# W_out of a hybrid mixer as three fp32r products, with its weights split on the chip

## Chip, cores and metric

One NeuronCore of a Trainium2 chip runs the whole kernel. The metric is the device time of one execution in microseconds (us). The engines are named as in the profile: PE (TensorE), DVE (VectorE), ACT (ScalarE), POOL (GpSimd) and SP (SyncE), whose queue issues most DMAs.

## What is computed

The input is 2048 tokens of 1024 values, all f32. There is one layer:

```python
h = layer_norm(x, ln_in_g, ln_in_b)
z = h @ w_in                                    # 1024 x 2176, columns shared by three mixers
y_a = a_gate_b * causal_conv(a_gate_c * a_val, width 3)            # 384 channels
v   = causal_conv(b_val * sigmoid(b_gate), width 31) + conv_b_b    # 384 channels
y_b = silu(layer_norm(v))
y_c = multiscale_pool(p_in) * pool_scale        # 256 channels, windows 2, 4, 8, 16
h = layer_norm(2**0.25 * h + concat(y_a, y_b, y_c) @ w_out, ...)   # w_out is 1024 x 1024
h = layer_norm(2**0.25 * h + grouped_moe(h, router(h)), ...)       # 32 experts, top 2 of one group
```

## The kernel before

All five engines have a program of their own, written out by hand, and semaphores join them. Tokens go in four chunks of 512 (`NC = 4`); a chunk has four row tiles of 128 tokens (`TPC = 4`). In the mixer part data lies with channels on partitions and tokens along the free dimension.

**Projection** (`projection`, L527 to L529). W_in has 17 tiles of 128 columns (`NZ`). Each is split once, in chunk 0, into a high fp32r part (ACT, L750) and a low part (POOL, L1401), and stored to DRAM; later chunks load the split tiles into a ring of three buffers (`wsp`, `RING`). A z tile is 8 k steps of three products, high x high, high x low and low x high, into one of two PSUM banks. ACT copies it out.

**Convolution and pooling** (`conv_b`, L1028 to L1035; `conv_a`, L1047 to L1053; `pool_windows`). DVE runs the 31 taps of mixer B in PSUM, one operation of 512 columns for each tap and each of three channel tiles, then the taps of mixer A and the pool windows. Mixer B's norm over channels takes two small products on PE (`channel_mean`, `channel_variance`) and an inverse root on DVE, three Newton steps on 128 x 512 values (`rsqrt`, L339 to L344).

**Mixing** (`mix_half`, L563). W_out lies whole in SBUF in f32. For each row tile and each half of 512 output columns PE makes eight f32 products with `yT`, the mixed channels, as the stationary operand. DVE adds the residual and takes statistics (L1109, L1111), ACT normalises (L787), POOL scales and shifts (L1395, L1397).

The programs are offset: PE projects chunk c, then mixes chunk c-1, and between the parts of the mixing it transposes the input of chunk c+1 (L508), which ACT and DVE split into `hT_hi` and `hT_lo` (L779, L1014). DVE's share of the taps of chunk c between those steps is written out in `TAPS_EARLY` and `TAPS_MIX`. Routing of chunk c-2 (`route_transposes`, L585; `route_logits`, L594) lies between the z tiles of chunk c. `MEAN_AT`, `VAR_AT` and `NORM_AT` name the z tiles behind which small steps stand.

After the last chunk comes a tail: mixing of chunk 3, routing, lists of tokens for each expert written by indirect DMAs (L1443), and a first addition of rows of zeros (L1466) by the code that later adds expert results. The expert part has 46 blocks of 128 rows in three fp32r products, from 802.3 us to about 1660 us, and the final norm.

## Time and profile before

| | before |
|---|---|
| median of 3 runs | 1742.35 us (1740.71 to 1742.67) |
| profiled execution | 1742.08 us, span 1740.1 us |
| PE busy | 1547.7 us (89%) |
| PE weight loads busy | 1172.2 us (67%) |
| DVE busy | 1240.1 us (71%) |
| ACT busy | 763.3 us (44%) |
| POOL busy | 660.8 us (38%) |
| mean granted PE clock | 0.948 of 2.4 GHz |
| HBM read, written | 323.13 MB, 78.71 MB |

Busy time counts from the first to the last instruction of the core, the span; some 2 us of the execution lie around it. Matmuls are pipelined: one of 128x128x512 in fp32r is shown as 389 ns long, so its pace is read from the starts. A busy share over the whole span is a mean over parts with different limits.

### The profile page before, as it was taken

What the parts mean: (1) busy time and instruction counts of PE and PEld (TensorE: products, weight loads), DVE (VectorE), ACT (ScalarE), POOL (GpSimd) and SP (SyncE); (2) the same over time, 40 slices, a digit from 0 to 9 for tenths busy, and PEclk for the clock granted to TensorE, in tenths of its full rate; (3) what the DMA queues carried; (4) which work ended last, traced back from release to release, by engine and by line L of the source; (5) the groups of instructions that cost most, each with busy time, mean ns of one, the idle gap of its engine ahead of it and who ended that gap; (6) DMA issues with size and microseconds to landing.
All of it is one profiled execution on the core that took longest, in us unless ns stands there. A gap on an engine that the chain in (4) does not pass through costs nothing.

```text
span 1740.1 us, 22590 instructions
## 1 busy us (share of the span) xinstructions
PE 1547.7 (89%) x6600; PEld 1172.2 (67%) x6601; DVE 1240.1 (71%) x1838; ACT 763.3 (44%) x832; POOL 660.8 (38%) x439
## 2 busy tenths in 40 slices
PE   3998999999999998825999999999999999999920
PEld 3777765886588554424878778877878878877810
DVE  4799587998768987545659556588354486588958
ACT  3321211221221021133668666688355577687823
POOL 3560312131210131464437335463334355463515
PEclk9999999999999998857999999999999999999965
DMA  7977551753076321117789956799656687799964
GB/s 276 381 285 302 208 183 49 258 202 145 25 252 208 145 87 59 44 54 254 252 278 350 349 193 231 255 363 378 219 193 204 206 290 268 266 364 378 361 244 180
DMA packets 132554, 401.87 MB, mean 231 GB/s; under 512 B 9600, under 2 KB 11136, under 8 KB 123792
## 3 DMA queue, kind: packets, MB, share of 16 engines
q1 hardware_dynamic: 110688, 325.22, 50.4%
q0 software_dynamic: 14880, 50.44, 11.8%
q10 hardware_dynamic: 6944, 25.69, 3.7%
q8 instruction: 22, 0.36, 0.1%
q14 instruction: 20, 0.16, 0.0%
HBM read 323.13 MB, written 78.71 MB: 231 GB/s over the span
## 4 chain that ended last, share of the span: by engine, by line
PE 73%; DVE 10%; DMA 8%; issue 3%; POOL 2%; ACT 1%; ACTq 0%; DVEq 0%; POOLq 0%; SPq 0%
PE bank L563 12%; PE bank L669 8%; PE bank L667 8%; PE bank L668 8%; PE bank L527 6%; PE bank L529 6%; PE bank L528 6%; PE bank L704 5%; PE bank L705 4%; PE bank L709 4%; DMA piece<-in_w_down 2%; DVE w_lo L1284 2%; PE bank L594 2%; PE bank L691 1%; DMA piece<-in_w_gate 1%
## 5 line engine op out<-in xcount | busy, mean ns | idle before, releaser
L1284 DVE TENSOR_TENSOR w_lo<-piece,w_hi 128x2048 fp32r<-128x2048 f32 x192 | 426.0, 2286 | 9.0 <-DMA token_lists<-entry_s,slot_i 7.2
L900 ACT ACTIVATE w_hi<-piece 128x2048 fp32r<-128x2048 f32 x192 | 361.6, 1912 | 20.7 <-DMA piece<-in_w_down 13.9
L667 PE MATMUL bank<-w_hi,xT_hi 128*128 128x512 f32 x736 | 287.2, 390 | 2.1 <-DVE xT_lo L1288 2.1
L669 PE MATMUL bank<-w_hi,xT_lo 128*128 128x512 f32 x736 | 287.3, 390 | 0.0
L668 PE MATMUL bank<-w_lo,xT_hi 128*128 128x512 f32 x736 | 287.0, 390 | 0.0
L563 PE MATMUL bank<-wout,yT 128*128 128x512 f32 x512 | 229.2, 607 | 3.8 <-DVE res L1109 3.8
L1031 DVE SCALAR_TENSOR_TENSOR bank<-vbuf,par,bank 128x512 f32<-128x512 f32 x348 | 231.6, 750 | 0.1
L527 PE MATMUL bank<-hT_hi,wsp 128*128 128x512 f32 x544 | 217.4, 400 | 5.2 <-DMA wsp<-w_in_split 4.1
L529 PE MATMUL bank<-hT_hi,wsp 128*128 128x512 f32 x544 | 212.8, 391 | 0.0
L528 PE MATMUL bank<-hT_lo,wsp 128*128 128x512 f32 x544 | 212.7, 391 | 0.0
L563 PEld LDWEIGHTS bank<-wout,yT 128*128 128x128 f32 x512 | 98.9, 195 | 124.7 <-issue 119.2
L1466 POOL DMA_INDIRECT row_sums<-ysb,idx_s x49 | 133.2, 2718 | 84.1 <-ACT ysb L913 78.4
L1295 DVE TENSOR_TENSOR hh<-bank,sig 128x512 f32<-128x512 f32 x46 | 31.7, 689 | 180.8 <-ACT sig L919 180.8
L667 PEld LDWEIGHTS bank<-w_hi,xT_hi 128*128 128x128 f32 x736 | 138.7, 188 | 31.3 <-issue 2.5
L669 PEld LDWEIGHTS bank<-w_hi,xT_lo 128*128 128x128 f32 x736 | 138.6, 188 | 28.9
L668 PEld LDWEIGHTS bank<-w_lo,xT_hi 128*128 128x128 f32 x736 | 138.6, 188 | 28.9
L704 PE MATMUL bank<-w_hi,hhT_hi 128*128 128x512 f32 x368 | 148.4, 403 | 10.1 <-ACT hhT_hi L928 9.9
L705 PE MATMUL bank<-w_lo,hhT_hi 128*128 128x512 f32 x368 | 145.0, 394 | 0.0
L1460 POOL COPY idx_g<-idx_all 128x4 int32 x46 | 10.0, 217 | 322.7 <-PE bank L663 311.8
L527 PEld LDWEIGHTS bank<-hT_hi,wsp 128*128 128x128 f32 x544 | 102.7, 189 | 28.6 <-DMA wsp<-w_in_split 4.4
L528 PEld LDWEIGHTS bank<-hT_lo,wsp 128*128 128x128 f32 x544 | 102.8, 189 | 22.7 <-issue 1.9
L529 PEld LDWEIGHTS bank<-hT_hi,wsp 128*128 128x128 f32 x544 | 102.7, 189 | 21.7
(186 smaller groups left out, 2169.4 us busy)
## 6 DMA issues: line engine op xcount, KB each, us to landing
piece<-in_w_gate SPq DMA_DIRECT2D x64, 1024.0 KB, 8.4
piece<-in_w_up SPq DMA_DIRECT2D x64, 1024.0 KB, 11.2
piece<-in_w_down SPq DMA_DIRECT2D x64, 1024.0 KB, 12.7
wsp<-w_in_split SPq DMA_DIRECT2D x51, 1024.0 KB, 5.4
w_in_split<-wsp SPq DMA_DIRECT2D x17, 1024.0 KB, 5.7
res<-in_w_in SPq DMA_DIRECT2D x17, 512.0 KB, 8.5
xin<-in_x SPq DMA_DIRECT2D x16, 512.0 KB, 6.0
h_scratch<-xin ACTq DMA_DIRECT2D x16, 512.0 KB, 6.8
```

Of the source, the lines that this page charges most:

```text
L527: T.matmul(bank, hi[:, k, :], hT_hi[:, k, :], start=(k == 0), stop=False)
L528: T.matmul(bank, hi[:, k, :], hT_lo[:, k, :], start=False, stop=False)
L529: last = T.matmul(bank, lo[:, k, :], hT_hi[:, k, :], start=False, stop=(k == KD - 1))
L563: last = T.matmul(bank[:], yT[:, k, i * P:(i + 1) * P], wout[:, k, half * 512:(half + 1) * 512], start=(k == 0), stop=(k == KD - 1))
L667: T.matmul(bank, lhs_hi, rhs_hi, start=start, stop=False)
L668: T.matmul(bank, lhs_hi, rhs_lo, start=False, stop=False)
L669: return T.matmul(bank, lhs_lo, rhs_hi, start=False, stop=stop)
L704: T.matmul(bank, hhT_hi[:, k, :], w_hi[p][:, k % 2, cols], start=(k == 0), stop=False)
L705: T.matmul(bank, hhT_hi[:, k, :], w_lo[p][:, k % 2, cols], start=False, stop=False)
L900: A.activation(w_hi[p][:], piece[p][:], ACT.Copy).then_inc(S["w_hi_done"], 1)
L1031: ch.open(V.scalar_tensor_tensor(acc, src, w, acc, ALU.mult, ALU.add))
L1284: V.tensor_tensor(w_lo[p][:], piece[p][:], w_hi[p][:].bitcast(F32), ALU.subtract).then_inc(S["w_lo_done"], 1)
```

## The change

W_out is no longer resident in f32. It is laid out as eight pieces of 512 KB, each with two k tiles of one half of the columns (`PAIRS`), and read from DRAM; ACT makes the high part of a piece (`mix_high`), POOL the low part (`mix_low`). The ring grows to five buffers, and pieces of W_out follow the z tiles in it. For the mixing of chunks 0 and 1 all eight pieces pass through the ring (`mix_tile`: a piece for four row tiles, four banks). For chunk 2 five pieces stay in the ring and three go to `wmix`, and chunk 3 uses the same eight again (`mix_rows`: one row tile and half at a time). The mixed values are split too: ACT writes `yhi` (`y_high`), POOL `yT_lo` (`y_low`). A product is three fp32r matmuls.

The order and the place of the vector work change with it. The first tap of each convolution goes to ACT (`first_tap_b`, `first_tap_a`). The input gain and bias are applied to the transposed input by ACT, one value for each partition, in the PSUM bank; POOL applies them to the rows for the residual. The channel variance is made for four row tiles on four partitions, so the inverse root works on 4 x 128 values, and PE spreads the result (`spread_rstd`). Statistics of four row tiles share one chain of small operations. From chunk 1 on `pool_windows` finishes a group in one operation instead of three. Transposes for chunks 2 and 3 use one bank. In the tail the last row tile's scale and shift go to DVE, the rows of zeros are written ahead of the last lists, and the first expert's weights load after the last mixing.

```diff
-RING = 3
+RING = 5
+AHEAD = 3
+NM = KD
+PAIRS = ((6, 7), (0, 1), (2, 3), (4, 5))
+Y_ORDER = (6, 7, 0, 1, 2, 3, 4, 5)
 RAW = 4
 TAPS_FIRST = (4, 16)
-TAPS_EARLY = (0, 3, 10, 20)
-TAPS_MIX = (None, (4, 5, 7, 8, 10, 11, 12, 13), (10, 11, 12, 14, 15, 16, 17, 18), (21, 23, 25, 27, 29, 31, 31, 31))
+TAPS_FILL = ((0, 0), (0, 0), (4, 6), (0, 0))
+TAPS_EARLY = (0, 4, 14, 24)
+TAPS_TURN = (2, 2, 2, 2, 2, 2, 0, 0)
+TAPS_ROWS = (1, 1, 1, 1, 1, 1, 1, 0)
...
+TAP0_AT = (7, 14, 7, 7)
+NORM_AT = (None, 11, 13)
+ROUTE_AT = (None, None, 4, 6)
+ROWS_2 = ((0, 0), (1, 0), (0, 1), (1, 1), (2, 0), (2, 1), (3, 0), (3, 1))
...
+def ring_at(c, m):
+    return m if c == 0 else NZ + (c - 1) * (NZ + NM) + m
...
+    wmix = na("wmix", [P, NM - RING, 2, KD, P], F32R)
...
+    X_BANKS = ((2, 3, 4, 5, 6, 7), (3, 4, 2), (2,), (2,))
...
+            def mix_tile(c, r):
+                g = ring_at(c + 1, NZ + r)
+                half, q = r // 4, r % 4
+                pe.wait_ge(S["mw_low"], c * NM + r + 1)
+                pe.wait_ge(S["y_low"], c * KD + 2 * (q + 1))
+                if r == 0:
+                    pe.wait_ge(S["b_norm"], (c + 1) * TA)
+                hi = mix_weights(c, r)[:, 0].rearrange("p k n -> p (k n)")
+                lo = mix_weights(c, r)[:, 1].rearrange("p k n -> p (k n)")
+                for i in range(TPC):
+                    if r == 0 and i < 2:
+                        pe.wait_ge(S["z_evac"], (c + 2) * NZ - 1 + i)
+                    if r == 4:
+                        pe.wait_ge(S["mix_taken"], mix_order(c, i, 0) + 1)
+                    bank = psum[mix_bank(c, i, half)][:]
+                    for n, k in enumerate(PAIRS[q]):
+                        cols = slice(n * CHUNK, (n + 1) * CHUNK)
+                        y_hi, y_lo = yhi[:, k, i * P:(i + 1) * P], yT_lo[:, k, i * P:(i + 1) * P]
+                        T.matmul(bank, y_hi, hi[:, cols], start=(q == 0 and n == 0), stop=False)
+                        T.matmul(bank, y_hi, lo[:, cols], start=False, stop=False)
+                        last = T.matmul(bank, y_lo, hi[:, cols], start=False, stop=(q == 3 and n == 1))
+                    if q == 3:
+                        last.then_inc(S["mix_ready"], 1)
+                    elif i == TPC - 1:
+                        last.then_inc(S["mix_step"], 1)
+                    if i == 1 and r >= 5:
+                        x_transposes(c + 2, ((4, 5, 7)[r - 5],))
+                if r < 4 or r == 6:
+                    x_transposes(c + 2, (r,))
+                if r in (4, 5):
+                    pool_map(c + 1, r - 4)
...
+            def mix_rows(c, i, half):
+                n = mix_order(c, i, half) - c * TPC * 2
+                if n == 0:
+                    pe.wait_ge(S["b_norm"], (c + 1) * TA)
+                    pe.wait_ge(S["mix_taken"], c * TPC * 2)
+                    if c == NC - 1:
+                        pe.wait_ge(S["conv_b_done"], NC * TA)
+                if c == NC - 2 and n in (2, 3):
+                    pe.wait_ge(S["z_evac"], NC * NZ - 3 + n)
+                banks = 4 if c == NC - 2 else 3
+                if n >= banks:
+                    pe.wait_ge(S["mix_taken"], c * TPC * 2 + n - banks + 1)
...
+                if c < NC - 1:
+                    for r in range(NM):
+                        mix_tile(c - 1, r)
+                else:
+                    for i, half in ROWS_2[:-1]:
+                        mix_rows(c - 1, i, half)
+                    pool_map(c, 0)
+                    mix_rows(c - 1, *ROWS_2[-1])
...
+            def mix_high(c, r):
+                if c == NC - 1 and r >= RING:
+                    act.wait_ge(S[f"wmix_ld{r - RING}"], 16)
+                else:
+                    g = ring_at(c, NZ + r)
+                    act.wait_ge(S[f"win_ld{g % RING}"], 16 * ring_loads(g))
+                w = mix_weights(c - 1, r)
+                A.activation(w[:, 0], raw_weights(c - 1, r), ACT.Copy).then_inc(S["mw_high"], 1)
...
+            def first_tap_b(c):
+                act.wait_ge(S["products"], c * NPAIR + pair_number(c, "b", TA - 1) + 1)
+                act.wait_ge(S["halo_v"], c + 1)
+                wait(act, "conv_b_done", c * TA)
+                for t in range(TA):
+                    A.activation(psum[ACC + t][:], vbuf[:, t, 0:CHUNK], ACT.Identity, bias=par_col(CBB0 + t),
+                                 scale=par_col(CB0 + t * KB)).then_inc(S["tap0_b"], 1)
...
+                    A.activation(bank, bank, ACT.Identity, bias=par_col(BI0 + j), scale=par_col(GI0 + j)).then_inc(S["x_scaled"], 1)
+                    act.wait_ge(S["x_scaled"], (c - 1) * KD + j + 1)
+                A.activation(hT_hi[:, j, :], bank, ACT.Copy).then_inc(S["hT_high"], 1)
...
+                rsqrt(n_ch, rs[0:TPC, 0, 0:P], rs[0:TPC, 1, 0:P], rs[0:TPC, 1, P:2 * P], psum[VAR][0:TPC, 0:P], signal="b_rstd")
+
             def conv_b_norm(c):
+                dve.wait_ge(S["spread"], c + 1)
+                for t in range(TA):
+                    dve.wait_ge(S["centred"], c * TA + t + 1)
+                    V.tensor_tensor(cb[:, t, :], cb[:, t, :], psum[VAR][:], ALU.mult).then_inc(S["b_norm"], 1)
...
+                if c >= 2:
+                    rows_mixed(c - 2)
+                if c == 1:
+                    conv_a(0)
                 conv_b(c - 1, range(done, KB))
+                if c > 1:
+                    conv_a(c - 1)
+                if c == 1:
+                    pool_windows(1)
+                centre(c - 1)
+                if c == 1:
+                    ln_in_stats(2)
+                if c == 3:
+                    pool_windows(3)
+                conv_b(c, range(TAPS_FILL[c][0]))
+                conv_b_rstd(c - 1)
+                conv_b(c, range(TAPS_FILL[c][0], TAPS_FILL[c][1]))
+                conv_b_norm(c - 1)
+                conv_b_gate(c - 1)
+                if c == 2:
+                    ln_in_stats(3)
+                conv_b(c, range(TAPS_FILL[c][1], TAPS_EARLY[c]))
+                done = TAPS_EARLY[c]
+                if c == 2:
+                    pool_windows(2)
                 if c + 1 < NC:
-                    ln_in_stats(c + 1)
-                centre(c - 1)
-                conv_a(c - 1)
-                if c + 1 < NC:
-                    gain_in(c + 1)
-                conv_b_norm(c - 1)
-                taps, done = TAPS_MIX[c], TAPS_EARLY[c]
-                conv_b(c, range(done))
-                pool_windows(c)
-                for i in range(TPC):
-                    if i == TPC - 1 and c + 1 < NC:
-                        hT_low(c + 1, 6)
-                        hT_low(c + 1, 7)
-                    for half in range(2):
-                        conv_b(c, range(done, taps[2 * i + half]))
-                        done = taps[2 * i + half]
+                    for j in range(KD):
+                        conv_b(c, range(done, done + TAPS_TURN[j]))
+                        done += TAPS_TURN[j]
+                        if j == 3:
+                            for i in range(TPC):
+                                mix_take(c - 1, i, 0)
+                        hT_low(c + 1, j)
+                        if j == 3:
+                            for i in range(TPC):
+                                half_stats(c - 1, i, 0)
+                    for i in range(TPC):
+                        mix_take(c - 1, i, 1)
+                else:
+                    for n, (i, half) in enumerate(ROWS_2):
+                        conv_b(c, range(done, done + TAPS_ROWS[n]))
+                        done += TAPS_ROWS[n]
                         mix_take(c - 1, i, half)
-                    mix_stats(c - 1, i)
-                    if i < TPC - 1 and c + 1 < NC:
-                        hT_low(c + 1, 2 * i)
-                        hT_low(c + 1, 2 * i + 1)
+                        half_stats(c - 1, i, half)
+                        if n == 3:
+                            mix_stats(c - 1, 0, 2)
+                        if n in (5, 7):
+                            mix_stats(c - 1, i, 1)
...
+            def mix_low(c, r):
+                w = mix_weights(c - 1, r)
+                pool.wait_ge(S["mw_high"], (c - 1) * NM + r + 1)
+                Q.tensor_tensor(w[:, 1], raw_weights(c - 1, r), w[:, 0].bitcast(F32), ALU.subtract).then_inc(S["mw_low"], 1)
+
+            def y_low(c, at):
+                for n in at:
+                    k = Y_ORDER[n]
+                    pool.wait_ge(S["y_high"], c * KD + n + 1)
+                    if k >= 2 * TA:
+                        pool.wait_ge(S["yc_done"], c * TP + n + 1)
+                    Q.tensor_tensor(yT_lo[:, k, :], yT[:, k, :], yhi[:, k, :].bitcast(F32), ALU.subtract).then_inc(S["y_low"], 1)
...
-                for t in range(TA):
-                    product(c, "a", t)
+                        affine_mix(c - 2, i)
+                    halo(vbuf, KB - 1, c, "conv_b_done", c * TA, "halo_v")
+                    for t in range(TA):
+                        product(c, "b", t)
+                    halo(ubuf, KA - 1, c, "conv_a_done", c * TA, "halo_u")
+                    y_low(c - 1, (2, 3, 4))
+                    product(c, "a", 0)
+                    mix_low(c, 0)
+                    y_low(c - 1, (5, 6, 7))
+                    product(c, "a", 1)
+                    mix_low(c, 1)
+                    mix_low(c, 2)
+                    product(c, "a", 2)
+                    mix_low(c, 3)
+                for r in range(4, NM):
+                    mix_low(c, r)
...
             pool.wait_ge(S["list_pad_st"], 16 * PADD)
             affine_mix(NC - 1, 0)
             affine_mix(NC - 1, 1)
+            affine_mix(NC - 1, 2)
             list_entries(0, 0)
-            affine_mix(NC - 1, 2)
-            affine_mix(NC - 1, 3)
             list_entries(0, 1)
+            zero_rows()
             list_entries(1, 0)
             list_entries(1, 1)
             def gather(j, source):
```

## Rows read from the trace of the kernel before

**Rows 1.** Stages of the span: us, busy us of each engine (instructions), clock, DMA share, GB/s
```profile
139.30:239.40 100.10, 100.10 (x421) 80.61 (x422) 78.44 (x125) 17.78 (x26) 18.80 (x11) 0.98 0.64 232
239.40:299.70 60.30, 60.30 (x166) 28.53 (x165) 45.50 (x101) 9.24 (x13) 15.85 (x8) 1.00 0.24 87
299.70:408.40 108.70, 108.70 (x517) 89.33 (x517) 104.28 (x170) 24.61 (x41) 25.32 (x13) 1.00 0.62 213
...
577.20:633.70 56.50, 56.50 (x133) 24.93 (x133) 48.62 (x108) 5.00 (x5) 16.01 (x7) 1.00 0.29 112
633.70:664.70 31.00, 20.47 (x109) 16.32 (x108) 28.04 (x50) 10.53 (x20) 6.87 (x2) 0.75 0.53 190
664.70:735.60 70.90, 66.19 (x157) 30.13 (x158) 42.03 (x141) 6.89 (x9) 25.42 (x18) 0.89 0.06 21
735.60:802.30 66.70, 17.19 (x85) 15.24 (x83) 33.72 (x98) 17.50 (x19) 36.85 (x35) 0.54 0.26 77
802.30:1740.10 937.80, 844.02 (x3864) 683.00 (x3864) 622.66 (x654) 592.77 (x585) 422.23 (x291) 0.96 0.81 280
```

**Rows 2.** PE in order of time, projection of chunk 0: start us, us, line, operation
```profile
99.66 0.39 PE L529 MATMUL bank<-hT_hi,wsp 128*128 128x512 f32 x1
...
125.96 0.39 PE L528 MATMUL bank<-hT_lo,wsp 128*128 128x512 f32 x1
```

**Rows 3.** The chain of waits, first mixing: start us, us, what
```profile
239.54 13.73 PE bank L563 x32
```

**Rows 4.** PE in order of time, second mixing
```profile
451.15 1.04 PE L508 MATMUL bank<-con_s,xin 128*128 128x128 f32 x8
452.02 7.03 PE L563 MATMUL bank<-wout,yT 128*128 128x512 f32 x16
```

**Rows 5.** Waits of PE before 800 us: total us, times, longest us
```profile
PE bank L527 <- DMA wsp<-w_in_split: 4.1, 1, 4.1
PE bank L563 <- DVE res L1109: 3.8, 1, 3.8
```

**Rows 6.** Groups of ACT before 800 us: busy us, mean ns, idle before
```profile
L779 ACT ACTIVATE hT_hi<-bank 128x512 fp32r<-128x512 f32 x32 | 17.8, 596 | 82.8 <-PE bank L508 82.8
L750 ACT ACTIVATE wsp<-res 128x1024 fp32r<-128x1024 f32 x17 | 17.7, 1053 | 13.3 <-DMA w_in_split<-wsp 13.3
```

**Rows 7.** Groups of POOL before 800 us
```profile
L1401 POOL TENSOR_TENSOR wsp<-res,wsp 128x1024 fp32r<-128x1024 f32 x17 | 43.3, 2548 | 28.2 <-ACT wsp L750 28.2
```

**Rows 8.** Two lines of DVE: duration ns min/median/max, first and last start us
```profile
L1031 DVE SCALAR_TENSOR_TENSOR bank<-vbuf,par,bank x348: 739/751/760, 71.0 to 618.7; 128x512 f32<-128x512 f32 x174
...
L1053 DVE TENSOR_TENSOR yT<-yT,gb x12: 678/684/2836, 195.0 to 648.9; 128x512 f32<-128x512 f32 x12
```

**Rows 9.** DVE in order of time, taps of chunk 0
```profile
149.58 14.58 DVE L1031 SCALAR_TENSOR_TENSOR bank<-vbuf,par,bank 128x512 f32<-128x512 f32 x22
```

**Rows 10.** DVE in order of time, inverse root, then a row operation of 128 columns
```profile
649.53 0.68 DVE L339 TENSOR_SCALAR rs<-bank 128x512 f32<-128x512 f32 x1
...
657.29 1.89 DVE L1097 TENSOR_TENSOR cb<-cb,rs 128x512 f32<-128x512 f32 x3
...
754.49 0.29 DVE L1175 TENSOR_TENSOR lr<-lg,rb 128x128 f32<-128x128 f32 x1 [14.56 <-ACT lg L812]
```

**Rows 11.** DMA issues before 800 us: KB each, median us to landing
```profile
wsp<-w_in_split SPq DMA_DIRECT2D x51, 1024.0 KB, 5.4
```

**Rows 12.** All engines in order of time, end of the routing
```profile
739.96 1.24 ACT L787 ACTIVATE res<-res,nmr,rstd 128x1024 f32<-128x1024 f32 x1 [2.55 <-DVE nmr L1119]
...
754.26 0.20 ACT L812 ACTIVATE lg<-bank 128x32 f32<-128x32 f32 x1 [3.73 <-PE bank L594]
...
780.48 13.30 DVE L1284 TENSOR_TENSOR w_lo<-piece,w_hi 128x2048 fp32r<-128x2048 f32 x6 [7.15 <-DMA token_lists<-entry_s,slot_i]
...
783.68 1.24 POOL L1493 DMA_DIRECT2D idx_all<-token_lists  x1
...
798.25 1.94 PE L663 MATMUL bank<-con_s,xg 128*128 128x128 f32 x8 [32.36 <-DMA xg<-h_scratch,idx_g]
```

More of the change, by code:

```diff
@@ L555, in mix_half @@
-            def mix_half(c, i, half):
-                if i == 0 and half == 0:
-                    pe.wait_ge(S["conv_a_done"], (c + 1) * TA)
-                    pe.wait_ge(S["y_done"], (c + 1) * TA)
-                    pe.wait_ge(S["yc_done"], (c + 1) * TP)
-                wait(pe, "mix_taken", (c * TPC + i - 1) * 2 + half + 1)
-                bank = psum[MIX + half]
-                for k in range(KD):
-                    last = T.matmul(bank[:], yT[:, k, i * P:(i + 1) * P], wout[:, k, half * 512:(half + 1) * 512],
-                                    start=(k == 0), stop=(k == KD - 1))
+                T.matmul(psum[pool_bank(c, t)][:], pw[:, t, :], dp[:, t, :], start=True, stop=True).then_inc(S["pool_y_ready"], 1)
@@ L816, in _ @@
                 norm_first(i)
-            for m in range(RING):
+            for m in range(AHEAD):
                 split_win(m)
@@ L1059, in pool_windows @@
                 wait(dve, "pool_y_ready", c * TP)
-                wait(dve, "logits_ready", (c - 1) * TPC)
+                wait(dve, "logits_ready", TPC if c > 1 else 0)
                 W = HALO + CHUNK
```

558 lines of the change are left out of this document (361 added, 197 removed).

## The prediction

> **What bounds the kernel now.** I read the stages first, because the shares over the whole span mix a projection, a mixing and an expert part that have different limits. The stages [rows 1] say: from 139.3 to 633.7 us TensorE (PE) is never idle, through three rounds of "project chunk c, then mix chunk c-1". VectorE (DVE) is nearly full in the projection of chunk 2 (104.3 of 108.7 us) but has about 15 us free in a mixing, so it is close behind PE and not the bound. From 633.7 to 802.3 us the last chunk's normalisation, mixing and routing run with a PE that is often idle. From 802.3 us on the code is the same in both kernels: 937.8 us that I carry over. The change can only act on the first 802.3 us.
>
> Then the pace of PE in its two kinds of work. In a projection 116 matmul starts lie between 99.66 and 125.96 us [rows 2], 0.227 us each; three such products are 0.680 us, a z tile of 24 is 5.44 us, and a chunk's 17 tiles are 92.5 us. In mixing the chain of waits holds 32 records of the f32 matmul in 13.73 us [rows 3]; a product of 128x128x512 is two records, so it takes 0.858 us. Eight transposes lie between two mixing groups 0.87 us apart [rows 4], 0.11 us each. The waits of PE [rows 5] show what else there is to win: 4.1 us for the first reloaded weight tile of chunk 1, and 3.8 us in the last mixing for a result row, which DVE takes late because routing work stands in front of it.
>
> **The change part by part.**
>
> 1. *Products.* 4 chunks x 64 f32 products become 4 x 64 x 3 fp32r ones. They have the shape and the form of the projection's matmuls (stationary 128x128, 512 columns moving), so I take the projection's pace: 256 x (0.858 - 0.680) = 45.6 us off PE, 11.4 us a chunk. In three chunks PE is the only bound [rows 1], so all of it is time, if nothing else becomes late. Bounds: 0 if another engine sets the pace; 45.6 if not.
>
> 2. *Splitting and streaming W_out.* 24 tiles of 512 KB are loaded instead of one 4 MB tensor, and each is split by ScalarE (ACT; 1.05 us [rows 6]) and GpSimd (POOL; 2.55 us [rows 7]). In the mixings of chunks 0 and 1 a ring slot comes free when tile r-5 is used, so a tile has four tiles of PE work, 21.8 us, to arrive and be split. The same queue lands a 1 MB tile in 5.4 us in the median [rows 11]; 5.4 + 1.05 + 2.55 = 9 us. Hidden by mixing matmuls; costed at 0, and the price beyond 21.8 us is in the slow rival. For chunk 2 three tiles go to memory that is only free when the last projection ends; that and the last product, which stands before a split in POOL's queue, make the first group of rows wait some 2 us. Chunk 3 finds everything there.
>
> 3. *The values mixed.* ACT writes high parts of the eight y tiles (8 x 0.6 us a chunk), POOL their low parts (8 x 1.3 us, half of the 1024-wide row), and POOL takes over the input gain, 4 more 1024-wide operations. With the eight weight tiles that is 20.4 + 10.4 + 10.2 = 41 us more a chunk on POOL; its stages show 15.9 and 25.3 us busy in 60.3 and 108.7 us [rows 1], so 82 of some 157. ACT gets 8 x 1.05 for weights, 8 x 0.6 for y, 8 x 0.6 for the gain now applied after the transpose, and 6 x 0.65 for first taps: 22 us on 34 of 157. Neither is full.
>
> 4. *What DVE loses.* Per chunk four 1024-wide gains (at least 4 x 2 x 0.68, by the 512-wide row [rows 8]), six first taps of 0.66 us (14.58 us for 22 [rows 9]), and the inverse root, now on 4 partitions of 128 columns: 11 steps of about 0.33 us (a 128-column step is 0.29 us long [rows 10]) for 11 steps from 649.53 to 657.29 us, 3.6 for 7.8 us. Together some 13.6 us of the 150 us that two stages show [rows 1], so about 136 in a round that shrinks from 169 to 157 us. DVE stays under PE, with 21 us free.
>
> 5. *The turn of a chunk.* Transposes for chunks 2 and 3 go one by one through one bank, after each mixing tile. A link is 0.43 us on PE, two ACT copies (1.2), one DVE subtraction (0.69), some 2.4 us with hand-over, and PE asks for it a tile later, 5.44 us. DVE does two taps (4.0 us) in between; its own cycle, 4.7 us, is under 5.9. At the middle DVE must take four half rows before their banks are free again: about 1 us of wait per round, twice. Cost 2 us.
>
> 6. *Start of chunk 1.* Before: 4.1 us of wait for DMA and 2.4 us of half clock (100.1 - 92.5 - 5.2 for mean and variance, 12 records of 0.43 us). After: no 4 MB load ahead of the reloads, so no DMA wait, but ACT has eight short operations (4.8 us) and then 16 copies (9.6 us), from about 126.8 to 141 us; PE's first tile ends near 143 us instead of 147. Gain 4 us; bounds -1 (all of the ACT chain late) and 6.5.
>
> 7. *Tail.* From 633.7 to 664.7 us [rows 1] two chains run side by side: normalisation on DVE, and routing of four row tiles through PE and ACT. The first loses 4.2 us, the second gets six more copies in ACT's queue between its steps. I take no change: bounds +3 and -8. In the last mixing the 3.8 us wait [rows 5] goes, since routing work now follows the take that frees the bank: 3.8 us. Moving the last row's scale and bias to DVE gives nothing, as row 2's transposes still wait behind ACT's last normalisation; 754.26 - 739.96 us [rows 12] stays 14.3. The zero rows are now written before the last lists: the list DMA was issued at 783.68 us, though the lists had landed at 780.48 [rows 12], so 3.2 us, I take 3. The order moved ahead waits for the last row's store, which then must be done before the lists are: it lands some 10 us before they are due. The expert's first weights load only after the last mixing; there are 60 us to the first expert matmul, for 6 MB. Hidden.
>
> Sum: 45.6 + 4 + 3.8 + 3 - 2 (turns) - 2 (chunk 2) = 52.4 us. The profiled execution took 1742.1 us for a span of 1740.1, 0.3 us under the median of the runs. 1742 - 52 = **1690 us**.
>
> **Shared reads of DVE and POOL.** DVE's tap into PSUM takes 739 to 760 ns in 348 executions, whatever POOL does; the gate multiply with both inputs in SBUF has a median of 684 and a maximum of 2836 ns [rows 8]. About 22 DVE operations a chunk have two such inputs, and each can wait up to 2.15 us: at most 47 us, of which 21 are free. That is the second rival.
> The Trainium skill, SBUF — State Buffer, section "Who interferes with whom", says that such a DVE instruction and a GpSimd instruction that reads SBUF exclude each other for a whole instruction, and one with at most one SBUF input does not; that rule speaks against giving POOL 41 us more a chunk, and the trace agrees in the two rows just named.
>
> **Rivals.**
>
> - *A, the forecast:* PE stays the bound through the rounds; 1680 to 1700 us. Chance 0.50.
> - *B, DVE is held up by POOL and comes late to a turn.* For: the long executions above, POOL twice as busy, and the pool windows (some 14 two-input operations) now right ahead of the turn to chunk 3, with 5.6 us of slack by my count and 3 in a link. Against: taps, two thirds of DVE's work, never wait. Price: 14 x 2.15 - 9 = 21 us at most in that turn, up to 10 in the tail; half of it is 15. 1705 us, from 1700 to 1722. Chance 0.24.
> - *C, the tail shrinks too:* the shorter chain of part 7 decides, 8 us, and the waits of part 5 don't appear, 4 us: 1678 us, from 1666 to 1680. Chance 0.15.
> - *D, slower: the ring of loads sets PE's pace.* A slot's cycle is its load and split, L, plus 5.44 us, over five slots; PE waits from L = 21.8 us on. Over 67 tiles (16 of W_out, 51 of W_in) 52 us are used up at 0.78 us a tile, that is at L = 25.7 us. For: the 4 MB load showed that this queue can be late. Against: 9 us by rows, and a ring of three with 10.9 us was met before without a stall from 139.3 us on. Price at L = 27 us: 67 x 1.04 = 70 us, 1760 us. Chance 0.05.
> - Between 1722 and 1739: 0.05; the gain going nowhere (within 0.2%, 3.5 us, about what a measurement of this kernel can tell from no change): 0.01.
>
> **How the numbers follow.** 1690 us. From 1670 to 1722 us takes in A, B and most of C: 0.85. Faster 0.94, same 0.01, slower 0.05.
>
> **What the profile after would show.** Mixing matmuls 0.227 us apart, some 43.5 us of them a chunk, with weight-tile waits of PE at nothing (D wrong). Mixings of 50 us instead of 60. Few PE waits for hT_lo; if they pass 5 us, B. Chunk 1's first tile done near 143 us. From the last matmul of the third mixing to the first of the fourth 31 us (A) or 23 (C). The first expert block 52 us earlier, at about 750 us, and 938 us from there to the end. What would make it wrong: a late engine in one of the new handovers that I counted as just in time, above all variance and root in chunk 1 (ready and needed at 201.5 us by my count), or a longer expert part, which nothing in the change explains.

## The result and the profile after

The changed kernel is slower, by 0.45%. It takes 1749.59 us in the median of 5 runs (1747.20 to 1753.26) against 1742.35 us (1740.47 to 1742.67) for the kernel before: ratio 1.0045, 95% interval 1.0029 to 1.0061. The forecast was 1690 us, with 0.05 on "slower". The profiled execution took 1748.3 us for a span of 1746.5.

First the same view of stages as [rows 1], for the changed kernel, from the start of the projection of chunk 1 on (us, busy us of PE, PE weight loads, DVE, ACT, POOL with instructions, clock, DMA share, GB/s):

```profile
137.40:248.50 111.10, 102.34 (x448) 81.94 (x447) 87.64 (x128) 28.20 (x42) 40.83 (x22) 0.96 0.51 189
248.50:300.00 51.50, 50.51 (x231) 39.91 (x229) 31.65 (x50) 19.13 (x26) 21.32 (x13) 1.00 0.44 143
300.00:417.30 117.30, 112.39 (x542) 91.80 (x543) 108.12 (x169) 37.22 (x57) 62.30 (x31) 0.99 0.63 224
417.30:474.10 56.80, 52.22 (x230) 40.93 (x228) 45.12 (x59) 19.01 (x26) 22.86 (x12) 0.97 0.31 112
474.10:600.30 126.20, 115.52 (x542) 94.01 (x543) 108.91 (x152) 32.74 (x53) 59.03 (x31) 0.96 0.55 192
600.30:647.50 47.20, 45.54 (x195) 36.18 (x194) 27.60 (x59) 9.42 (x9) 27.09 (x12) 1.00 0.12 45
647.50:689.30 41.80, 28.55 (x136) 22.89 (x136) 27.71 (x49) 17.44 (x31) 15.68 (x11) 0.67 0.37 139
689.30:747.90 58.60, 54.76 (x246) 44.10 (x245) 46.03 (x141) 7.87 (x11) 19.64 (x11) 0.94 0.12 46
747.90:810.00 62.10, 14.26 (x62) 12.65 (x61) 36.55 (x100) 16.41 (x17) 40.89 (x39) 0.52 0.50 168
810.00:1746.50 936.50, 844.65 (x3864) 683.56 (x3864) 622.82 (x654) 592.94 (x585) 428.50 (x291) 0.96 0.81 280
```

The expert part is as long as before (936.5 for 937.8 us). Each mixing is shorter, as forecast. The first is the second line here, 51.5 us against 60.3. But each projection is longer: from first to last matmul start 110.9, 117.2 and 125.9 us instead of 99.9, 108.8 and 108.8, that is 36.5 us. From the third mixing to the fourth it is 42.3 us instead of 33.2. In [rows 1] PE was busy for every microsecond of three rounds. Here it is idle for some 9, 5 and 11 us of the three projections, and the clock is below 1.00 there (0.96, 0.99 and 0.96).

PE in order of time in the first mixing (start us, us, line) shows products of nearly the forecast's cost. Starts are 0.23 us apart, 0.70 us for three, against 0.858 us for one f32 product [rows 3]:

```profile
262.05 0.39 PE L677 MATMUL bank<-wsp,yhi 128*128 128x512 f32 x1
262.28 0.40 PE L678 MATMUL bank<-wsp,yhi 128*128 128x512 f32 x1
262.52 0.40 PE L679 MATMUL bank<-wsp,yT_lo 128*128 128x512 f32 x1
262.75 0.39 PE L677 MATMUL bank<-wsp,yhi 128*128 128x512 f32 x1
```

The waits of PE before 810 us, the counterpart of [rows 5] (total us, times, longest us):

```profile
PE bank L629 <- DVE cb L1253: 18.3, 3, 8.8
...
PE bank L643 <- DVE rs L384: 9.7, 2, 7.9
...
PE bank L599 <- DVE hT_lo L1229: 6.1, 6, 3.7
...
PE bank L636 <- ACT yT L945: 3.8, 2, 3.5
...
PE bank L714 <- POOL wsp L1678: 1.7, 1, 1.7
```

No load of a weight tile is among them, and the last line is the split that the prediction had named. L629 is the channel mean. It stands in PE's queue behind a fixed z tile (`MEAN_AT`), and three times out of three it waits for `cb`, the last tap of conv_b. So DVE is late in each projection. What it does there is seen in order of time at the start of chunk 1, DVE first and then POOL:

```profile
140.34 17.00 DVE L1263 SCALAR_TENSOR_TENSOR yT<-ubuf,par,yT 128x512 f32<-128x512 f32 x6
157.26 4.09 DVE L1267 TENSOR_TENSOR yT<-yT,gb 128x512 f32<-128x512 f32 x3
```

```profile
140.34 2.40 POOL L1666 TENSOR_TENSOR xin<-xin,rowp 128x1024 f32<-128x1024 f32 x1
142.70 2.85 POOL L1664 TENSOR_TENSOR xin<-xin,rowp 128x1024 f32<-128x1024 f32 x1
145.63 2.73 POOL L1666 TENSOR_TENSOR xin<-xin,rowp 128x1024 f32<-128x1024 f32 x1
148.32 2.85 POOL L1664 TENSOR_TENSOR xin<-xin,rowp 128x1024 f32<-128x1024 f32 x1
```

Six operations of conv_a that need 0.74 us each take 17.0 us, 2.8 us each, one POOL operation for each DVE operation. POOL's are the input gain and bias. POOL may start them as soon as PE has turned the chunk's input (L1664 waits for `x_turned`), and eight of them run back to back. At the start of chunk 2 they meet the statistics of the mixed rows, a chain of operations on 128x4 values. DVE, then POOL:

```profile
304.37 2.42 DVE L379 TENSOR_SCALAR nwv<-mv 128x4 f32<-128x4 f32 x1
306.82 2.32 DVE L380 TENSOR_SCALAR rstd<-nwv 128x4 int32<-128x4 int32 x1
309.18 0.16 DVE L382 SCALAR_TENSOR_TENSOR nwt<-rstd 128x4 f32<-128x4 f32 x1
309.38 2.26 DVE L383 TENSOR_TENSOR nwt<-nwt,nwv 128x4 f32<-128x4 f32 x1
311.67 2.32 DVE L384 SCALAR_TENSOR_TENSOR rstd<-nwt,rstd 128x4 f32<-128x4 f32 x1
```

```profile
304.37 2.40 POOL L1666 TENSOR_TENSOR xin<-xin,rowp 128x1024 f32<-128x1024 f32 x1
306.72 2.40 POOL L1664 TENSOR_TENSOR xin<-xin,rowp 128x1024 f32<-128x1024 f32 x1
309.20 2.42 POOL L1666 TENSOR_TENSOR xin<-xin,rowp 128x1024 f32<-128x1024 f32 x1
```

Operations of 0.16 us last as long as what is left of POOL's. Not every one: of the chain's twelve steps five were held, two slipped in where one POOL operation followed another, and the last five ran in 0.16 us each once POOL's row of operations was over. The durations of two lines over the whole span (ns min/median/max), beside [rows 8], say which operations can be caught: the taps into PSUM never, conv_a more often than not.

```profile
L1249 DVE SCALAR_TENSOR_TENSOR bank<-vbuf,par,bank x336: 735/748/755, 81.3 to 633.3; 128x512 f32<-128x512 f32 x168
```

```profile
L1263 DVE SCALAR_TENSOR_TENSOR yT<-ubuf,par,yT x24: 737/2296/2951, 140.3 to 660.1; 128x512 f32<-128x512 f32 x24
```

I add up how much longer DVE's operations are than the shortest of their line and shape (differences of a few ns left out), from 32 us to the expert part, and call it the excess. It is 48 us before, 22 of them in the projection of chunk 0 where DVE is not late for anything, and 98 us after: 15, 16, 19 and 22 us in the four projections, 9 in the mixings and 17 from the third mixing's end on.

### The profile page after: what moved, and what is told of

Read it like the earlier page. It is cut to its first block, busy times and chain, and to the rows that moved or that the text cites. A ratio compares the mean times of both kernels' runs of the same rounds, so it can differ in the third digit from the quotient of the medians.

```text
span 1746.5 us, 23411 instructions
## 1 busy us (share of the span) xinstructions
PE 1527.0 (87%) x6960; PEld 1235.1 (71%) x6961; DVE 1227.7 (70%) x1698; ACT 838.1 (48%) x936; POOL 794.7 (46%) x505
## 3 DMA queue, kind: packets, MB, share of 16 engines
q1 hardware_dynamic: 113104, 333.62, 51.5%
## 4 chain that ended last, share of the span: by engine, by line
PE 61%; DVE 23%; DMA 6%; issue 5%; ACT 3%; POOL 1%; ACTq 0%; DVEq 0%; SPq 0%; POOLq 0%
PE bank L830 8%; PE bank L828 8%; PE bank L829 8%; DVE bank L1249 5%; PE bank L865 4%; PE bank L620 4%; PE bank L621 4%; PE bank L622 4%; PE bank L866 4%; PE bank L870 4%; DMA piece<-in_w_down 3%; DVE w_lo L1558 2%; DVE yT L1263 2%; PE bank L747 2%; PE bank L852 1%
## 5 line engine op out<-in xcount | busy, mean ns | idle before, releaser
L1249 DVE SCALAR_TENSOR_TENSOR bank<-vbuf,par,bank 128x512 f32<-128x512 f32 x336 | 223.5, 747 | 0.1
L897 ACT ACTIVATE raw<-bank 128x512 f32<-128x512 f32 x48 | 28.6, 595 | 195.1 <-PE bank L622 177.4
L1787 POOL DMA_INDIRECT xg<-h_scratch,idx_g x47 | 95.5, 2031 | 43.3 <-POOL idx_g L1785 36.7
## 6 DMA issues: line engine op xcount, KB each, us to landing
piece<-in_w_up SPq DMA_DIRECT2D x64, 1024.0 KB, 11.4
res<-in_w_in SPq DMA_DIRECT2D x17, 512.0 KB, 10.7
```

The lines of the kernel that those rows point to most:

```text
L1249: ch.open(V.scalar_tensor_tensor(acc, src, w, acc, ALU.mult, ALU.add))
```

## The experiments

Theory S: POOL's operations hold DVE's whenever the DVE operation reads two SBUF inputs, and where that hits a chain that PE waits for, PE pays. Rivals: O, the new order leaves conv_b too little time whatever POOL does; P, PE still sets the pace and the products cost more than counted; L, the low parts (31 of the 41 us a chunk that POOL got) are the cost. A fifth account, that the others simply wait for POOL's results, finds little in the trace: between the start of chunk 1 and the experts PE waits 1.7 us for POOL, DVE never, and ACT once for 17.7 us, behind which PE did not wait. Some kernels leave work out; routing then changes, and with it the expert part. So I read them by the start of the first expert matmul. The forecast had it at 802.3 - 52.4 = 749.9 us, the changed kernel has it at 810.0.

| kernel | total us, median | first expert matmul | projections 1, 2, 3 | mixings 0, 1, 2, 3 |
|---|---|---|---|---|
| before | 1742.35 | 802.3 | 99.9, 108.8, 108.8 | 58.0, 58.0, 54.5, 70.5 |
| changed | 1749.59 | 810.0 | 110.9, 117.2, 125.9 | 50.8, 56.3, 46.7, 58.1 |
| e1_affine_in | 1763.12 | 787.4 | 100.5, 111.6, 116.7 | 50.8, 56.2, 46.7, 60.5 |
| e2_affines | 1726.58 | 772.7 | 100.4, 111.6, 110.2 | 50.8, 56.1, 46.7, 57.0 |
| e4_two_products | 1728.56 | 788.3 | 110.9, 117.7, 122.7 | 42.5, 50.7, 35.8, 55.6 |
| e5_pool_light | 1686.48 | 754.3 | 100.9, 110.0, 110.2 | 50.1, 50.1, 44.2, 53.7 |
| e6_no_low_parts | 1746.26 | 799.0 | 111.5, 118.1, 122.8 | 50.1, 50.1, 44.2, 60.9 |
| f1_affine_after_conv_a | 1747.73 | 806.3 | 107.0, 117.2, 124.3 | 50.8, 56.2, 46.8, 60.4 |
| f2_conv_a_after_centre | 1747.79 | 808.2 | 107.4, 117.9, 124.2 | 50.8, 56.2, 46.7, 60.5 |
| h2_psum_operand | 1747.03 | 806.1 | 107.0, 117.2, 124.3 | 50.8, 56.2, 46.7, 60.4 |
| g1_chunk1 | 1740.88 | 801.1 | 100.6, 117.9, 125.9 | 50.8, 56.3, 46.7, 58.1 |
| g2_chunks12 | 1725.95 | 784.5 | 100.7, 110.1, 122.8 | 50.8, 50.8, 46.7, 57.9 |
| g3_all_places | 1720.08 | 781.3 | 100.7, 110.1, 116.1 | 50.8, 50.8, 46.8, 61.0 |
| h1_tail | 1714.75 | 774.8 | 100.8, 110.0, 116.2 | 50.8, 50.8, 46.8, 60.4 |

All edits are to the changed kernel; stage lengths are from the first to the last matmul start.

### e1_affine_in: input gain and bias cut short

```diff
-Q.tensor_tensor(xin[:, i, :], xin[:, i, :], rowp[:, 0, :], ALU.mult)
+Q.tensor_tensor(xin[:, i, 0:8], xin[:, i, 0:8], rowp[:, 0, 0:8], ALU.mult)
```
and the same for the bias in chunks 1 to 3.

> Changed kernel, but for chunks 1 to 3 POOL applies the input gain and bias to 8 of 1024 columns (the rest of the residual rows goes without them; what is projected is scaled elsewhere and stays). Theory S (POOL's two-input operations, back to back right after each turn, hold VectorE's two-input operations for whole operations): the six-operation conv_a group of chunk 0's values takes 5 us instead of 17 at the start of projection 1, the statistics chain at the start of projections 2 and 3 runs at some 0.3 us a step, projection 1 falls from 110.9 to about 100 us, projection 2 from 117.2 to about 111, projection 3 from 125.9 to about 118; about 25 us in all, 1725 us. Theory O (the new order of VectorE's and PE's work leaves too little time between conv_b's last tap and the channel mean, whatever POOL does): projections stay above 108, 115 and 123 us, 1745 us or more. Theory P (PE itself: the three products cost more than counted): no change, 1749 us.

Experts start 22.6 us earlier (25 expected), and the projections are as theory S has them. The six operations of conv_a:

```profile
140.65 4.05 DVE L1263 SCALAR_TENSOR_TENSOR yT<-ubuf,par,yT 128x512 f32<-128x512 f32 x6
```

The mean's waits for conv_b are gone. The excess fell from 98 to about 67 us. The total went up all the same, since the expert part from its first to its last matmul is 36 us longer with this routing. The total is no evidence on the question, and its forecast of 1725 us missed that.

### e2_affines: gain and bias after mixing cut short too

```diff
-r = res[:, i, :]
+r = res[:, i, 0:8]          # and rowp[:, 2, 0:8], rowp[:, 3, 0:8]
```

> As the run with a short input gain and bias, and POOL also applies the gain and bias after mixing to 8 of 1024 columns (the mixed rows go without the rest, so routing differs somewhat; times are read from stages ahead of the experts). Theory S: a further 9 us in projection 3 (its conv_a group takes 4.5 us instead of 13.5) and 5 us or more in the tail; experts start some 40 us earlier than in the changed kernel, 1710 us. Theory O and theory P: less than 5 us together.

Another 14.7 us, 37.3 together (40 expected): 6.5 in projection 3, where conv_a had met these operations, the rest from the third mixing on. Excess 38 us. The total of 1710 us that was expected was missed, again because the expert part is longer with this routing (by 17 us).

### e4_two_products: less PE work

```diff
-T.matmul(bank, y_hi, lo[:, cols], start=False, stop=False)      # in both mixing functions
```

> Changed kernel without the product of y's high part and W_out's low part in the mixing: 256 of 768 mixing matmuls left out, 58 us of PE at 0.227 us. Theory P (PE still sets the pace): 55 to 60 us less, 1690 to 1695 us. Theory S or O (VectorE's round sets the pace): the mixings shrink by up to 14 us each where PE set them, but the projections that follow grow by nearly as much, as conv_b's end does not move; of three rounds little comes back, and the last mixing gives 14 us at most: 15 to 25 us less in all, 1725 to 1735 us.

58 us of PE are gone and 21.7 us come back. The first mixing is 8.3 us shorter and the second 5.6, while projection 2 did not shrink. It did not grow either (117.7 us), as had been expected of the projections behind a shorter mixing. Theory P falls: PE alone does not set the pace of the mixer part here, though part of each mixing is its own.

### e5_pool_light and e6_no_low_parts: the low parts, with and without the gains

```diff
-Q.tensor_tensor(w[:, 1], raw_weights(c - 1, r), w[:, 0].bitcast(F32), ALU.subtract)
+Q.tensor_tensor(w[:, 1, :, 0:1], raw_weights(c - 1, r)[:, :, 0:1], w[:, 0, :, 0:1].bitcast(F32), ALU.subtract)
-Q.tensor_tensor(yT_lo[:, k, :], yT[:, k, :], yhi[:, k, :].bitcast(F32), ALU.subtract)
+Q.tensor_tensor(yT_lo[:, k, 0:w], yT[:, k, 0:w], yhi[:, k, 0:w].bitcast(F32), ALU.subtract)   # w = 8 after chunk 0
```

> Short gain and bias before and after mixing as in the run e2_affines, and POOL also does next to nothing for the low parts: 8 columns of each W_out tile, 8 of 512 columns of each y tile after chunk 0; the mixing's matmuls read high parts in their place, in the same number and shape. Theory S (whatever POOL operation reads two inputs holds VectorE's): the 17 us by which VectorE's operations of chunk 2's pool windows and of the middle mixing are still longer than their shortest go, the second mixing falls from 56.1 to about 51 us with its 3.7 us wait for the turned low part, and the first expert matmul starts 5 to 10 us earlier than in e2_affines, at 763 to 768 us. Theory L (the low parts cost nothing): within 2 us of e2_affines, 772.7 us.

> The changed kernel with full gains and biases, but next to nothing done by POOL for the low parts of W_out and of y, as in e5_pool_light. If the added low parts (31 of the 41 us a chunk that POOL got) were what costs, experts would start some 40 us earlier (770 us). Theory S with the place as the point (only what collides with a chain of two-input VectorE operations costs, and the gains and biases do that): first expert matmul at 798 to 803 us instead of 810, projections 1 and 3 within 3 us of 110.9 and 125.9, about 1740 us.

With nearly all of POOL's two-input work gone, experts start at 754.3 us, 4.4 us from the forecast's 749.9. That is 18.4 us earlier than in e2, where I had expected 5 to 10: 6.0 in the second mixing, 4.7 from the third mixing to the fourth, 3.3 in the fourth, 2.5 in the third, the rest in small parts. (e3, a first form of e5, gave no result; its expectation on record was 750 to 760 us.) Some 5 of the 18.4 us are not DVE set free. PE's 1.7 us wait for POOL's split is gone, and in the first two mixings of e5 and e6 the matmuls are 0.229 us apart, 0.233 in the changed kernel and g2 (0.227 and 0.230 in the last two), some 3 us over the four. These two runs read high parts in the place of the low ones; why that is quicker is open. The stages of e5, same columns as above:

```profile
137.20:238.40 101.20, 100.58 (x449) 81.52 (x448) 71.69 (x128) 28.26 (x42) 14.14 (x22) 0.99 0.56 208
238.40:289.10 50.70, 49.63 (x229) 39.81 (x228) 31.50 (x50) 19.12 (x26) 6.83 (x19) 1.00 0.45 146
289.10:399.30 110.20, 110.12 (x542) 91.34 (x543) 96.24 (x177) 37.32 (x57) 15.99 (x24) 1.00 0.66 239
399.30:450.00 50.70, 49.65 (x230) 39.84 (x228) 32.17 (x51) 19.12 (x26) 4.38 (x17) 1.00 0.35 125
450.00:560.40 110.40, 110.29 (x542) 91.16 (x543) 86.97 (x152) 32.81 (x53) 10.73 (x24) 1.00 0.62 219
```

PE is busy nearly all through the rounds again, and the chain that DVE, ACT and PE make is the same as in the changed kernel. So the order has time enough, and theory O falls. Low parts alone (e6) give 11.0 us, not 40: theory L is at most a part. Their place is the end of a round. The second mixing goes from 56.3 to 50.1 us, and in g2 below, where the low parts stay and the pool windows are moved away from them, to 50.8 us.

### h2_psum_operand: the same POOL work, one operand elsewhere

```diff
+held = psum[2 + t][:] if c == 0 else yT[:, t, :]
-ch.open(V.scalar_tensor_tensor(yT[:, t, :], src, w, yT[:, t, :], ALU.mult, ALU.add))
+ch.open(V.scalar_tensor_tensor(held if j == 1 else yT[:, t, :], src, w, yT[:, t, :] if j == 1 else held, ALU.mult, ALU.add))
```

> The changed kernel, POOL's work and its place untouched; at the start of chunk 1 conv_a's first three operations write their sums to PSUM instead of SBUF and the next three read them there, so that these read one input from SBUF instead of two. Theory S (what counts is two SBUF inputs on VectorE): the first three and the three gate products take about 2.8 us each as before, the second three 0.75 us: the group of six 10 to 11 us instead of 17.0; the mean's wait in chunk 1 (8.8 us) falls by as much, experts at 804 to 806 us, 1744 us. A theory of slowness in general (SBUF bandwidth, or VectorE's semaphores waiting for POOL) has all six at 2.8 us still and 1749 us.

The two halves of conv_a of chunk 0, ns min/median/max, first and last start:

```profile
L1266 DVE SCALAR_TENSOR_TENSOR bank<-ubuf,par,yT x3: 2746/2889/2891, 140.1 to 145.6; 128x512 f32<-128x512 f32 x3
L1266 DVE SCALAR_TENSOR_TENSOR yT<-ubuf,par,bank x3: 731/733/734, 148.4 to 149.7; 128x512 f32<-128x512 f32 x3
```

Same instruction and size, one right behind the other, and POOL busy without a break beside both: with two inputs in SBUF 2.9 us, with one 0.73 us. Behind them come the three gate products, with two inputs in SBUF again, 2.2 us each in the mean:

```profile
150.38 6.54 DVE L1271 TENSOR_TENSOR yT<-yT,gb 128x512 f32<-128x512 f32 x3
```

In the changed kernel these took 4.1 us, as POOL's row ended sooner beside them. So only part of the 6.7 us that conv_a won was left: the mean's wait fell from 8.8 to 5.0 us, less than expected, and experts start 3.9 us earlier (4 to 6 expected). The total of 1747.0 us (1744.9 to 1750.9) lies too near the changed kernel's 1749.6 (1747.2 to 1753.3) to say more. The durations are the direct evidence for the mechanism.

### f1_affine_after_conv_a and f2_conv_a_after_centre: another order

```diff
 for c in range(1, NC):
+    if c == 1:
+        halo(ubuf, KA - 1, c, "conv_a_done", c * TA, "halo_u")
     for i in range(TPC):
         affine_in(c, i)
```
and in f2 `conv_a(c - 1)` behind `centre(c - 1)` in chunks 2 and 3.

> Same work as the changed kernel. In chunk 1 POOL copies the halo of u, which waits for conv_a of chunk 0, before the four gains and biases instead of after them, so that they run beside convolution taps that read PSUM; the store of those rows is queued two tiles later. Theory S: conv_a group 5 to 7 us instead of 17, projection 1 about 101 us instead of 110.9, experts at 799 to 801 us, 1739 us. Theory O: no gain, or a loss because products come later.

> As f1, and in chunks 2 and 3 VectorE does conv_a of the chunk before behind the channel mean's subtraction instead of ahead of it. Theories S and O both expect the mean's waits of PE (4.2 and 5.4 us) and the half clock behind them to go: projections 2 and 3 at about 112 and 118 us, experts at 785 to 790 us, 1727 us. If conv_a only moves the lateness on (to the high parts of y, the variance or the turn), less than 5 us of it shows.

Both missed their size. In f1 conv_a took 4.1 us and conv_b ended 16 us earlier, at 175.4 us, but projection 1 lost only 3.9 us. The store of the rows, which this edit queues later, made the load of chunk 2 late; its statistics stand ahead of the inverse root on DVE, and the spread of the root waited instead of the mean:

```profile
207.27 2.07 PE L643 MATMUL bank<-rs,con_s 4*128 4x128 f32 x8 [3.73 <-DVE rs L384]
...
342.73 4.54 PE L629 MATMUL bank<-cb,onesd 128*128 128x512 f32 x6 [4.16 <-DVE cb L1253]
```

f2 gained nothing over f1. Its expectation had the order wrong: conv_b already stood ahead of conv_a in chunks 2 and 3, so moving conv_a cannot help a mean that waits for conv_b. The second line, the mean's wait of 4.2 us, is unchanged in f2.

### g1, g2, g3, h1: POOL's operations placed beside work they cannot hold

g1 mends f1, g2 adds chunk 2, g3 chunk 3, h1 the tail. None leaves out any work. The edits in short, not line by line (g2 also issues one gain and bias after mixing behind the first product, and g3 moves one ACT copy):

```diff
+MEAN_AT, VAR_AT, SPREAD_AT of chunk 1: 6, 8, 9; NORM_AT 14; ln_in_stats(2) behind conv_b_gate        # g1
+if c == 2: pool.wait_ge(S["mix_stat"], 1)   # ahead of affine_in; pool_windows(2) ahead of 22 taps    # g2
+c == 3: the same wait; affine_mix between the products; conv_a behind centre; windows behind gate    # g3
+pool.wait_ge(S["b_rstd"], NC)               # in the tail, ahead of y_low(3, (0, 1))                  # h1
```

> As f1_affine_after_conv_a, and TensorE's mean, variance and root of chunk 0 stand one tile earlier, with the input statistics of chunk 2 (whose load f1 made late) behind the gate instead of ahead of the root. Theory S: the root's wait of 3.7 us that f1 got goes too; projection 1 at 100 to 102 us (107.0 in f1, 110.9 in the changed kernel), experts at 799 to 801 us, 1739 us. Theory O (the order is short of time by itself): 105 us or more.

> As g1, and in chunks 2 and 3 POOL issues the fourth gain and bias after mixing behind the first product; in chunk 2 it starts the input gains only when the statistics of the mixed rows are done, and VectorE does the pool windows ahead of 22 taps, where POOL has nothing to do, instead of right before the turn. Theory S: statistics chain of chunk 2 at 0.2 us a step instead of 2.3, no mean wait (4.2 us before), projection 2 at 110 to 112 us instead of 117.2, second mixing 51 us instead of 56.3 with its 3.7 us wait gone; experts at 787 to 791 us, 1727 us. If the wait only moves to POOL's products or the routing, projection 2 stays at 115 us or more.

> As g2, and in chunk 3 the input gains wait for the statistics, the gains after mixing run between the products, conv_a stands behind the mean's subtraction and the pool windows behind the gate; in the tail ScalarE writes the high parts of y ahead of one copy of logits. All of the changed kernel's work is done. Theory S: projection 3 at 114 to 118 us instead of 125.9 and 2 to 4 us less from the third mixing to the fourth; experts at 774 to 782 us, 1712 to 1720 us, faster than the kernel before and than the changed one. If POOL's own queue is now the late one, projection 3 stays above 121 us and the total above 1722 us.

> As g3_all_places, and before the last mixing POOL waits for the root of chunk 3 before it makes chunk 3's first low parts and the last two of chunk 2's gains and biases, so that conv_a and the root's chain run without it. All work is done. Theory S: conv_a's group 4 to 5 us instead of 9.3, TensorE's wait for the root 4 us instead of 9.6, the fourth mixing some 6 us earlier, experts at 774 to 777 us, 1714 us. If the routing chain through row tile 3 is what the fourth mixing waits for, the delayed gain makes it late: no gain, or 1 to 5 us lost.

The starts of the experts came out at 801.1 (799 to 801 expected), 784.5 (787 to 791), 781.3 (774 to 782) and 774.8 us (774 to 777). The projections are 100.7, 110.1 and 116.1 us in g3. The 2 to 4 us that g3 was to give from the third mixing to the fourth did not come: that stretch is 42.3 us in g2 and g3, and the fourth mixing is 61.0 us instead of 57.9. In h1 the stretch is 36.4 us. The statistics chain of chunk 2 in g2, where POOL waits for it:

```profile
294.90 0.17 DVE L379 TENSOR_SCALAR nwv<-mv 128x4 f32<-128x4 f32 x1
295.11 0.17 DVE L380 TENSOR_SCALAR rstd<-nwv 128x4 int32<-128x4 int32 x1
295.31 0.16 DVE L382 SCALAR_TENSOR_TENSOR nwt<-rstd 128x4 f32<-128x4 f32 x1
295.51 0.16 DVE L383 TENSOR_TENSOR nwt<-nwt,nwv 128x4 f32<-128x4 f32 x1
```

The waits of PE before 775 us in h1 have no mean among them, and the root's is 4.2 us instead of 9.7:

```profile
PE bank L643 <- DVE rs L384: 4.2, 2, 2.8
...
PE bank L599 <- DVE hT_lo L1229: 2.9, 5, 1.3
```

g3 takes 1720.08 us (ratio to before 0.9871, 0.9853 to 0.9889), and h1 1714.75 us (0.9829, 0.9808 to 0.9851): faster than the kernel before and than the changed one, with all of the work done. POOL's busy time in h1 is the same, 791 us against 795, and the excess is still about 67 us of the 98, most of it now where PE does not wait.

## Why the prediction was wrong

The step that failed is the last sentence of part 4, "DVE stays under PE, with 21 us free", and with it the price of rival B. The mechanism stood in the text and was priced at 15 us, at most 21 in one turn and 10 in the tail. It cost up to 810.0 - 754.3 = 55.7 us, by e5; up to, since some 5 us of that are not DVE's (the split and the pace of matmuls, in e5 above) and since e5 also frees DVE of what POOL held in the kernel before. Placement alone, with all the work kept, brought back 35.2 us of it (h1). The outcome, slower than before, had 0.05, and that for rival D, which did not occur. Two things were wrong with the price of B.

- *Place.* I weighed a round's sum of DVE work against its length. What PE waits for is the part of DVE's queue between the turn and conv_b's last tap, and that part has little slack. In chunk 1 conv_a and its gate took 21.1 us instead of 5.9, and 8.8 of the 15.2 us came out as a wait, so some 6 us were free. In chunk 3 the statistics chain took 13.0 us where it takes 2.3 alone; of these 10.7 us 5.4 came out. The 21 us lay later in the round. Rival B looked for the collision at the turn to chunk 3. It was there, but small: the second mixing took 56.3 us, and 50.8 in g2. POOL's input gains run right behind every turn, and that was the larger part.
- *Size.* The unit is the POOL operation, whatever the size of DVE's. The count of 22 operations a chunk left out the statistics chain, of whose twelve steps of 0.16 us five took some 2.3 us.

Point by point:

1. *Products:* right in kind, but a smaller gain. Mixings of 51.5, 56.8 and 47.2 us; the first fell by 8.8 us where 11.4 was said. By their starts its 192 matmuls take 46.2 us, 0.72 us a product, since they are 0.233 and not 0.227 us apart and the first behind each break is slower. In e5 the stage is 50.7 us.
2. *W_out split and streamed:* right. No load of a weight tile made PE wait, and the first group of rows of chunk 2 waited 1.7 us for the split that was named (2 us). Rival D did not occur.
3. *POOL's load:* right in sum, 62.3 + 22.9 = 85 us in the second round for 82. What it holds up was not in the sum.
4. *DVE's own work:* it fell by more than said. In e5 the second round has 96.2 + 32.2 = 128 us of it, against 104.3 + 43.1 in the same two stages before: 19 us less, not 13.6, some of it time in which the kernel before had been held too. The inference from it failed, as above.
5. *The turn:* in the second mixing 3.7 us of wait for `hT_lo` and a lower clock (0.97) instead of 2 us. With pool windows and low parts apart (g2) the stage is 50.8 us, like the first.
6. *Start of chunk 1:* the DMA wait went, as said, but the first matmul starts at 137.4 us and, at half clock until 139.7, the first tile ends at 144.2 us instead of 147.3: 3.1 us earlier, where 4 was said.
7. *Tail:* from the third mixing to the fourth "unchanged" failed, 42.3 us for 33.2: conv_a took 9.3 us, the root's steps up to 1.2. Without contention (e5) it is 33.6, so the part's own sum held. From the fourth mixing to the experts 62.5 us for 67.1, 4.6 us less where 3 was said. The fourth mixing itself fell by 12.4 us (15.2 said): the 3.8 us wait for a result row is gone, but the routing products in it now wait 3.8 us for ACT.

The lateness also cost clock. The granted clock is 0.96 in projections 1 and 3, with stretches of 3 to 7 us at the lower level (1.2 of 2.4 GHz) in or right behind the waits for the mean and the root. In e5, where these waits are gone but for 0.6 us, it is 0.99 and 1.00.

The Trainium skill, SBUF — State Buffer, section "Who interferes with whom", has the rule by which this comes out: a DVE instruction with two SBUF inputs and a GpSimd instruction that reads SBUF exclude each other for a whole instruction; one with at most one SBUF input does not contend, unless it runs in a 2-port performance mode. The traces agree on the tap operations (2.9 us with two, 0.73 us with one, h2), and the last section has the exception, which the prediction's wording left out. The prediction quoted the rule and then averaged it away.

Of the 60.1 us between forecast and result 55.7 went with POOL's two-input operations: 22.6 the input gains, 14.7 the gains after mixing, 18.4 the low parts once those are gone (11.0 on their own). The last 4.4 us can be placed by the stages of e5. The first two mixings gave 9.0 us each, where 11.4 less 1 for the turn was forecast: 2.7 us short. Up to the end of projection 1 it is 0.9 us ahead of the kernel before, where 4 was forecast, and projections 2 and 3 are 1.1 and 1.3 us longer than before, where nothing was: 5.6 us short. In all three PE's small matmuls for mean, variance and root take 6.0 us by their starts (2.2, 2.7 and 1.1) instead of 4.4 to 4.5: the variance is now 24 narrow ones, and spreading the root is new. The prediction put nothing for them. From the third mixing on e5 won 3.9 us more than forecast.

That chunk 3's projection in h1 is still 6 us longer than in e5 goes with a wait of 2.8 us for the root (497.3 to 500.1 us) and the lower clock level right behind it, from 500.1 to 506.9 us. The root was late behind conv_a and its gate, which took 17.9 us beside POOL; that they are the cause was not tried.

## What to carry over

When work moves to an engine with free time, don't ask whether the sum fits, but which chain runs beside it in each place, and whether each operation there can be held by it. Where two engines exclude each other, each operation of the chain can cost as much as one of the other engine's, until that engine's queue runs dry, so a chain of tiny steps is the worst neighbour (2.3 us became 13.0); put the long operations beside work that cannot be held (here, taps that accumulate in PSUM), or make them wait for the chain. And a fixed place in an in-order queue, like the mean's, turns any lateness past its slack into idle time of PE, with half clock behind it.

## What the runs showed of the hardware

The hold works both ways, and not evenly. Where POOL had its operations queued back to back, DVE got one in for each of POOL's, or two when one was only 0.16 us long. In chunk 2 of the changed kernel DVE was the one with two-input operations queued, nine of them, and a POOL copy of 128x90 values, which takes 0.26 us in the kernel before and in f2, where they do not stand beside it, lasted until they were over. It lasts 5.83 or 5.84 us in e1, e2, e4, e5, e6, f1, g1 and h2 too. POOL, then DVE:

```profile
347.15 5.84 POOL L1650 COPY vbuf<-vbuf 128x90 f32<-128x90 f32 x1 [8.96 <-DVE cb L1253]
```

```profile
347.00 4.06 DVE L1263 SCALAR_TENSOR_TENSOR yT<-ubuf,par,yT 128x512 f32<-128x512 f32 x6
350.98 1.89 DVE L1267 TENSOR_TENSOR yT<-yT,gb 128x512 f32<-128x512 f32 x3
```

Also held were operations with one SBUF input: `tensor_scalar` on 128x4 values from SBUF to SBUF (2.42 us, L379 above), and the gate's `tensor_scalar` on 128x512, three of which take 1.6 us in projection 1 and 6.0 in h1, there beside a gain, a bias and the first of the low parts on POOL:

```profile
634.16 6.02 DVE L1323 TENSOR_SCALAR cb<-cb,par 128x512 f32<-128x512 f32 x3
```

The Trainium skill, SBUF — State Buffer, "Who interferes with whom", lists `tensor_scalar` among the operations that can enter a mode using the shared ports; these lines agree. The statistics operation on the same kind of input was not held: L1337 took 672 to 696 ns in 32 executions, four of them from 475.67 us on, beside POOL's gains.
